# Banded attention and two feed-forward blocks on one core: score banks filled in pairs, PLAIN 6 to 5

## The chip, the core and the metric

The kernel runs on one core of a Trainium2 chip. The metric is the device time of one execution in microseconds. The core's engines run their own instruction lists side by side and meet at semaphores: TensorE (PE: matmuls and transposes; PEld is its weight load), VectorE (DVE), ScalarE (ACT), GpSimd (POOL) and SyncE (SP), which here only starts DMAs. Matmul results land in PSUM, which the kernel uses as eight banks of 512 fp32 columns (`PS[:, bank, column]`).

## The reference, cut

A net of three blocks on x of 512 x 1024 in fp32: a first mixer of differential attention and retention, then an mLSTM mixer and a feed-forward network (FFN), then windowed attention and a second FFN, then a norm.

```python
def window_attn_mixer(h, positions, w_in, sink, w_out):      # 16 query heads, 4 key heads, head size 64
    proj = h @ w_in
    q, k = rope(q, positions), rope(k, positions)             # q in 4 blocks of 128 rows
    scores = jnp.einsum('bcqhgd,bckhd->bchgqk', q, k_band) * (hd ** -0.5)   # a block and its neighbours
    scores = jnp.where(mask[None, :, None, None], scores, -jnp.inf)
    m = jnp.maximum(jnp.max(scores, axis=-1), sink_l)
    p = jnp.exp(scores - m[..., None])
    denom = jnp.sum(p, axis=-1) + jnp.exp(sink_l - m)
    out = jnp.einsum('bchgqk,bckhd->bcqhgd', p, v_band)
    return (out / denom...).reshape(B, S, Hq * hd) @ w_out

def swiglu(h, w_in, w_out):
    gate, up = h @ w_in[..., :D_FF], h @ w_in[..., D_FF:]     # D_FF = 2816
    return (jax.nn.silu(gate) * up) @ w_out

for i in range(2):
    x = x + (mlstm_mixer, window_attn_mixer)[i](rmsnorm(x, norm_mix_w[i]), ...)
    x = x + swiglu(rmsnorm(x, norm_ffn_w[i]), ffn_w_in[i], ffn_w_out[i])
```

## The kernel before, in words

**Precision.** Every fp32 product is made of three fp32r matmuls (`mm3`, `pair3`): each operand is split into a high part, which ScalarE copies (`WH`, `XH`, `TH`), and a low part, which VectorE subtracts (`WL`, `XL`, `TL`). A weight chunk comes by DMA into `RAW` and is split part by part: unit `w` (ScalarE, L1091) makes the high, unit `v` (VectorE, L1399) the low 512 columns. The same pair of steps turns a rotated query in `FT` into `FR`: `rr` on ScalarE, then the low half on VectorE.

**The order.** `make_plan` writes TensorE's steps in order and gives each other unit a place counted in those steps. `P.side(at, unit)` puts a unit at `at + SHIFT.get(unit, 0)`; `SHIFT` is a table of numbers by hand. `units()` sorts all by place, and every engine runs its own instructions of that one list in order, with waits for semaphores. A number in SHIFT therefore moves a unit on all engines that have a part in it.

**The FFNs.** Each FFN has 22 chunks of 256 gate and up columns. The first `PLAIN` of them are plain: two tiles (`fg`, `fu`) of four steps, six matmuls of 512 columns a step, 48 in all, and two evictions. From chunk PLAIN on a chunk is made in seven products of 12 matmuls of 256 columns, 84 in all (`seven`): a 2 x 2 block product with seven weight parts in place of four. Two of the parts are sums that VectorE makes (`vs`), one a negated copy (`ng`, ScalarE), one is added up by two DMAs from GpSimd's queue (`ws`). The partial sums are put together by `s1`, `s4`, `s6` on ScalarE and `s2`, `s3`, `s5`, `s6` on VectorE; `fmul` and `fl` finish the hidden values. The other operand needs sums and differences of x: `xn` saves x in `XN`, `ts` makes the sums, `th` splits them into `TH`, `TL`. Four products of the seven use them; three use x itself, and for these, after the last plain step, the six units `bs` overwrite XH (ScalarE) and XL (VectorE) in place: 0 to 3 for product 1, 4 and 5 for products 4 and 6. Product 5 needs a sum of partial results (`st`).

**The mLSTM's head steps.** `op(hd, i)` multiplies the states of head hd with the values, five matmuls of 258 columns (128x258, from `VF`, `FP`) that the trace records as ten; `op.0.0` is the first, and waits for VectorE's update of the states in `FP` (L1405). It stands among plain `fm` steps.

**Windowed attention.** It has 32 items n: head group `pr = n // 8`, query block `qb = n // 2 % 4`, half `g = n % 2`. An outer block (qb 0 or 3) sees 256 keys, an inner one 384. The stages of an item:
- `a1`: TensorE makes the scores of two heads into banks 2 and 3, six matmuls of 64 rows (`pair3`); VectorE evicts each bank with `tensor_tensor_reduce` (L1919), adding the band mask and taking the maximum.
- `a2`: ScalarE's exp (L1094), VectorE's reciprocal (L1928) and scaling (L1402).
- `a3`: TensorE transposes (L1009) into banks 4 and 5, ScalarE copies them into `VF`.
- `a4`, odd n only: TensorE multiplies with V into bank 6 (`128*64`), ScalarE copies to `G`.
- `mix`: splits `G` into `FR` for the output projection `o1`.

Before its first matmul `a1` waits for `scev 48 + 2n`, which is reached when item n-1 is evicted from both banks. Between the attention steps stand the remaining steps of the query projections (`fm`) and of the output projection (`o1`). The rotation of a query is `rq` (VectorE, three operations FT<-FT of 512 columns, after SP's four DMAs that swap the halves, L2099), then `rr`.

## Time and profile before

| | us |
|---|---|
| runs, lowest to highest | 1417.24 to 1420.42 |
| median of the runs | 1419.96 |
| the profiled execution | 1418.82 |
| its span | 1417.0 |
| TensorE busy | 1396.5 |
| VectorE busy | 943.8 |
| ScalarE busy | 701.0 |

The span is what the trace covers, 1.8 us less than the time of the same execution. Times inside the trace count from the span's start. A row of a timeline has start, duration, engine, source line, operation and buffers; an `x6` is six alike in one row, and the bracket at its end is the idle time ahead of it and who ended that. TensorE's records overlap, so two rows are compared by their starts. The kernel's stages in the span: the first mixer until 288 us, the mLSTM until 526, the first FFN until 874, windowed attention with its projections until 1058, the second FFN and the last norm to the end.

### The profile page before, as it was taken

To read this page: it belongs to the slowest core of one execution; us is meant where nothing else is said; L and a number is where in the kernel's file an instruction comes from. 1 tells how busy PE (TensorE), PEld (TensorE's weight loads), DVE (VectorE), ACT (ScalarE), POOL (GpSimd) and SP (SyncE) were. 2 spreads that over 40 slices of the span, in tenths; PEclk is the share of its full clock that TensorE was granted. 3 is DMA by queue.
4 is the path that set the end of the run, shared out by engine and by line. 5 is a ranking of instruction groups with operands and counts; after the bars stand their busy time and mean duration, and the time that the engine had idled before them with its cause. 6 is when DMAs were issued, how large, how long until landed. Compare 5 with 4: busy or idle time off the path is not lost.

```text
span 1417.0 us, 21057 instructions
## 1 busy us (share of the span) xinstructions
PE 1396.5 (99%) x8006; PEld 1186.1 (84%) x8006; DVE 943.8 (67%) x1939; ACT 701.0 (49%) x1409; POOL 109.9 (8%) x172
## 2 busy tenths in 40 slices
PE   9999999999999999999999999999999999999998
PEld 8777766887888888898899988866688898899987
DVE  6566655566577667883489754768667793488743
ACT  6655543445445353562356543568743563366533
POOL 0111001000000000110111000001000110111000
PEclk9999999999999999999999999999999999999999
DMA  7211111123132122553566523312022543567421
GB/s 252 93 60 60 61 60 60 45 90 123 60 99 80 60 89 77 147 130 106 142 152 157 131 82 115 112 53 83 31 89 77 147 121 114 132 156 171 116 93 68
DMA packets 44372, 144.99 MB, mean 102 GB/s; under 512 B 5297, under 2 KB 7985, under 8 KB 37361
## 3 DMA queue, kind: packets, MB, share of 16 engines
q1 hardware_dynamic: 34624, 126.61, 27.2%
q0 software_dynamic: 9216, 16.78, 7.0%
q8 instruction: 64, 1.05, 0.3%
q10 hardware_dynamic: 432, 0.27, 0.1%
q14 instruction: 36, 0.29, 0.1%
HBM read 138.78 MB, written 2.23 MB: 100 GB/s over the span
## 4 chain that ended last, share of the span: by engine, by line
PE 94%; DVE 3%; ACT 1%; issue 1%; DMA 1%; SPq 0%; POOLq 0%; DVEq 0%; POOL 0%; ACTq 0%
PE PS L718 91%; PE PS L1009 1%; PE PS L737 1%; DVE WL L1399 1%; DVE FT L1399 1%; DVE FT L1919 0%; DMA FT<-rows 0%; SPq L2099 0%; DMA FT<-FT 0%; PE PS L985 0%; ACT FT L1091 0%; DVE G L1399 0%; DVE FT L1405 0%; ACT L1091 0%; DVE FP L1405 0%
## 5 line engine op out<-in xcount | busy, mean ns | idle before, releaser
L1399 DVE TENSOR_TENSOR WL<-RAW,WH 128x512 fp32r<-128x512 f32 (+1 forms) x452 | 293.8, 675 | 95.5 <-ACT WH L1091 95.2
L718 PE MATMUL PS<-XH,WH 128*128 128x512 f32 (+1 forms) x952 | 340.3, 358 | 0.0
L718 PE MATMUL PS<-FR,WH 128*128 128x512 f32 (+1 forms) x1132 | 339.6, 383 | 0.7 <-DVE G L1399 0.7
L718 PE MATMUL PS<-XH,WL 128*128 128x512 f32 (+1 forms) x952 | 330.7, 347 | 0.0
L718 PE MATMUL PS<-XL,WH 128*128 128x512 f32 (+1 forms) x952 | 330.0, 347 | 0.0
L1091 ACT ACTIVATE WH<-RAW 128x512 fp32r<-128x512 f32 (+1 forms) x452 | 263.4, 612 | 133.2 <-PE PS L718 118.3
L718 PEld LDWEIGHTS PS<-FR,WH 128*128 128x128 f32 x1132 | 208.4, 188 | 42.0 <-issue 1.3
L718 PE MATMUL PS<-FR,WL 128*128 128x512 f32 (+1 forms) x566 | 216.0, 382 | 0.0
L718 PEld LDWEIGHTS PS<-XH,WH 128*128 128x128 f32 x952 | 179.6, 189 | 26.5 <-issue 5.8
L718 PEld LDWEIGHTS PS<-XH,WL 128*128 128x128 f32 x952 | 179.6, 189 | 23.3
L718 PEld LDWEIGHTS PS<-XL,WH 128*128 128x128 f32 x952 | 179.8, 189 | 20.8 <-issue 1.0
L718 PE MATMUL PS<-TH,WH 128*128 128x256 f32 x512 | 144.8, 283 | 2.0 <-DVE FT L1399 1.7
L718 PE MATMUL PS<-TH,WL 128*128 128x256 f32 x512 | 144.4, 282 | 0.0
L718 PE MATMUL PS<-TL,WH 128*128 128x256 f32 x512 | 144.3, 282 | 0.0
L718 PEld LDWEIGHTS PS<-FR,WL 128*128 128x128 f32 x566 | 106.4, 188 | 20.6
L1399 DVE TENSOR_TENSOR XT<-XT,PS 128x512 f32<-128x512 f32 (+1 forms) x58 | 38.7, 667 | 116.8 <-PE PS L718 116.8
L1091 ACT ACTIVATE FT<-FT 128x256 f32<-128x256 f32 (+3 forms) x97 | 40.1, 416 | 148.9 <-DVE FT L1399 82.1
L718 PEld LDWEIGHTS PS<-TH,WH 128*128 128x128 f32 x512 | 96.9, 189 | 2.9 <-DVE WL L1399 1.9
L718 PEld LDWEIGHTS PS<-TL,WH 128*128 128x128 f32 x512 | 96.6, 189 | 0.2
L718 PEld LDWEIGHTS PS<-TH,WL 128*128 128x128 f32 x512 | 96.5, 188 | 0.0
L1982 POOL TENSOR_TENSOR SC<-SC,MH 128x1 f32<-128x1 f32 (+3 forms) x39 | 40.0, 1024 | 713.5 <-DVE SC L1402 713.5
L1399 DVE TENSOR_TENSOR FT<-FT,PS 128x256 f32<-128x256 f32 x160 | 67.2, 420 | 32.3 <-PE PS L718 28.7
(150 smaller groups left out, 1842.5 us busy)
## 6 DMA issues: line engine op xcount, KB each, us to landing
RAW<-in_f_in SPq DMA_DIRECT2D x64, 256.0 KB, 5.1
RAW<-in_f_in SPq DMA_DIRECT2D x32, 512.0 KB, 4.1
RAW<-in_w_in SPq DMA_DIRECT2D x12, 1024.0 KB, 4.8
RAW<-in_m_in SPq DMA_DIRECT2D x12, 1024.0 KB, 4.8
RAW<-in_f_in SPq DMA_DIRECT2D x12, 1024.0 KB, 4.8
RAW<-in_f_oa SPq DMA_DIRECT2D x16, 768.0 KB, 4.6
RAW<-in_f_ob SPq DMA_DIRECT2D x16, 640.0 KB, 3.9
RAW<-in_f_in POOLq DMA_DIRECT2D x32, 256.0 KB, 5.4
```

Source lines behind the costliest of these rows:

```text
L718: return e.matmul(o, l, r, start=start, stop=stop, skip_group_check=True)
L737: t = e.transpose(PS[:, b, c128(i)], src(i), IDN)
L1009: t = e.transpose(PS[:, 4 + u, c128(k)], FT[:, 6 + 2 * (n % 3) + u, c128(k)], IDN)
L1091: return e.activation(o, i, f, scale=scale) if accum is None else e.activation(o, i, f, scale=scale, accum_out=accum)
L1399: return e.tensor_tensor(o, a, b, op)
L1982: return e.tensor_tensor(o, i, MH[:, 0:n], ALU.pow)
```

## The change

`PLAIN` goes from 6 to 5: in each FFN the sixth chunk is made in seven products, and 34 of the 44 chunks are so in place of 32. XN starts at slot 10 of FP in place of 12, the `bs` units follow the fifth chunk.

The score banks: the new function `a_at(n)` gives the columns of an item. Inner blocks keep 0 to 384. In outer blocks the even item takes columns 0 to 256 and the odd one 256 to 512 of the same banks. The odd item no longer waits for the even item's eviction but for the one before; VectorE evicts the even item only when the odd one's matmuls are done too.

`SHIFT` has some 200 numbers changed or added: the attention units, the weight parts `w`, `v` of chunks 38 to 44 and 73 to 91, `bs`, `vs`, and `op.0.0` one step later.

```diff
-PLAIN = 6
+PLAIN = 5
...
-    ("a1", 0): 0.5, ("a1", 6): 0.5, ("a1", 8): 0.5, ("a1", 9): 0.5, ("a1", 11): 0.5, ("a1", 15): 0.5, ("a1", 16): -1,
+    ("a1", 0): 1.25, ("a1", 1): 0.25, ("a1", 2): 1, ("a1", 3): 1, ("a1", 4): 1, ("a1", 6): 0.25, ("a1", 7): -0.75,
+    ("a1", 8): -0.5, ("a1", 9): -0.5, ("a1", 10): -0.5, ("a1", 11): 0.5, ("a1", 14): 0.5, ("a1", 15): 0.5,
...
+    def a_at(n):
+
+        if n // 2 % 4 in (1, 2):
+            return slice(0, 384)
+        return slice(256 * (n % 2), 256 * (n % 2) + 256)
...
             p.wait_ge("ropr", 4 + 2 * pr if pr else 2 + g)
-            p.wait_ge("scev", 48 + 2 * n)
+            p.wait_ge("scev", 48 + 2 * (n - 1 if a_at(n).start else n))
...
-            for t in pair3([PS[:, 2 + m, 0:kk.stop - kk.start] for m in range(2)],
+            o = a_at(n).start
+            for t in pair3([PS[:, 2 + m, o:o + kk.stop - kk.start] for m in range(2)],
...
-                p.wait_ge("sc", 48 + 2 * n + u + 1)
+                p.wait_ge("sc", 48 + 2 * (n + 1 if a_at(n).stop == 256 else n) + u + 1)
...
-                    out=FT[:, 6 + 2 * (n % 3) + u, 0:w], in0=PS[:, 2 + u, 0:w], in1=CO[:, mo:mo + w], scale=1.0,
+                    out=FT[:, 6 + 2 * (n % 3) + u, 0:w], in0=PS[:, 2 + u, a_at(n)], in1=CO[:, mo:mo + w], scale=1.0,
```

The edit lengthens the file, so that L718, L1399, L1402, L1405, L1919 and L1928 of before are L745, L1427, L1430, L1433, L1947 and L1956 of after.

VectorE at the seam of the first FFN, before, from the last weight parts of the plain stage. `FT<-PS,RB` is the eviction of the last plain tile, the `XL` rows are `bs`, `FT<-FT` is `fmul`, `FT<-FT,PS` are the sums of the first chunk of seven.

```order
L1399 TENSOR_TENSOR FP<-RAW 128x512
L1399 TENSOR_TENSOR WL<-FP,WH 128x512
L1399 TENSOR_TENSOR FT<-PS,RB 128x512
L1399 TENSOR_TENSOR XL<-FP,XH 128x256 x4
L1399 TENSOR_TENSOR XL<-FP,XH 128x4x256
L1405 SCALAR_TENSOR_TENSOR XL<-FP,XH 128x4x256
L1399 TENSOR_TENSOR WL<-RAW,WH 128x512
L1399 TENSOR_TENSOR FT<-FT 128x512
L1399 TENSOR_TENSOR FT<-FT,PS 128x256 x3
```

The same place after:

```order
L1427 TENSOR_TENSOR WL<-FP,WH 128x512
L1427 TENSOR_TENSOR XL<-FP,XH 128x256 x3
L1427 TENSOR_TENSOR FT<-PS,RB 128x512
L1427 TENSOR_TENSOR XL<-FP,XH 128x256
L1427 TENSOR_TENSOR XL<-FP,XH 128x4x256
L1433 SCALAR_TENSOR_TENSOR XL<-FP,XH 128x4x256
L1427 TENSOR_TENSOR FT<-FT 128x512
L1427 TENSOR_TENSOR FP<-RAW 128x512
L1427 TENSOR_TENSOR FT<-FT,PS 128x256
L1427 TENSOR_TENSOR WL<-RAW,WH 128x512
```

Three of the four small `bs` now stand ahead of the last eviction, and a sum of weight blocks (`FP<-RAW`) has moved behind them.

TensorE around items 8 to 11 of attention, before. `FR 128x256` are the scores of items 8 and 9, `FR 128x384` those of 10 and 11, `CO,FT` the transposes of item 8.

```order
L718 MATMUL PS<-XH,WL 128x512
L718 MATMUL PS<-FR 128x256 x12
L718 MATMUL PS<-XH,WH 128x512
L718 MATMUL PS<-XL,WH 128x512
L718 MATMUL PS<-XH,WL 128x512
L718 MATMUL PS<-XH,WH 128x512
L718 MATMUL PS<-XL,WH 128x512
L718 MATMUL PS<-XH,WL 128x512
L718 MATMUL PS<-FR 128x384 x6
L1009 MATMUL PS<-CO,FT 128x128 x4
L718 MATMUL PS<-FR 128x384 x6
```

After, the same items; the next scores (item 11) come after another such step and the transposes:

```order
L745 MATMUL PS<-XH,WL 128x512
L745 MATMUL PS<-FR 128x256 x12
L745 MATMUL PS<-XH,WH 128x512
L745 MATMUL PS<-XL,WH 128x512
L745 MATMUL PS<-XH,WL 128x512
L745 MATMUL PS<-XH,WH 128x512
L745 MATMUL PS<-XL,WH 128x512
L745 MATMUL PS<-XH,WL 128x512
L745 MATMUL PS<-FR 128x384 x6
L745 MATMUL PS<-XH,WH 128x512
L745 MATMUL PS<-XL,WH 128x512
```

A projection step has moved from ahead of item 8 to between items 10 and 11. The wait inside the `x12` of items 8 and 9 does not show in the order; it is gone for item 9 by the diff above.

VectorE ahead of items 8 and 9, before: `FT<-FT x3` is `rq.5`, `FR<-FT,FR` the low half of query part 5 (`rr.5`), `FR<-G,FR` is `mix`, and the ISA rows are the evictions of L1919.

```order
L1399 TENSOR_TENSOR FR<-FT,FR 128x512
L1399 TENSOR_TENSOR WL<-RAW,WH 128x512 x2
L1399 TENSOR_TENSOR FR<-G,FR 128x512 x2
L1399 TENSOR_TENSOR FT<-FT 128x512 x3
L1399 TENSOR_TENSOR WL<-RAW,WH 128x512
L1399 TENSOR_TENSOR FR<-FT,FR 128x512
L1399 TENSOR_TENSOR WL<-RAW,WH 128x512
L1919 ISA FT,SC<-PS,CO,SC 128x256
```

After:

```order
L1427 TENSOR_TENSOR WL<-RAW,WH 128x512 x2
L1427 TENSOR_TENSOR FT<-FT 128x512 x3
L1427 TENSOR_TENSOR FR<-FT,FR 128x512
L1427 TENSOR_TENSOR FR<-G,FR 128x512 x2
L1427 TENSOR_TENSOR FR<-FT,FR 128x512
L1427 TENSOR_TENSOR WL<-RAW,WH 128x512
L1947 ISA FT,SC<-PS,CO,SC 128x256
```

The low half of part 4 and the two `mix` have moved from ahead of the rotation `rq.5` to between it and the low half of part 5.

TensorE at `op.0.0`, before (`VF,FP`), and after it. Between the steps of plain matmuls:

```order
L718 MATMUL PS<-XL,WH 128x512
L718 MATMUL PS<-XH,WL 128x512
L718 MATMUL PS<-VF,FP 128x258 x5
L718 MATMUL PS<-XH,WH 128x512
L718 MATMUL PS<-XL,WH 128x512
```

After, with one more step of six ahead:

```order
L745 MATMUL PS<-XL,WH 128x512
L745 MATMUL PS<-XH,WL 128x512
L745 MATMUL PS<-XH,WH 128x512
L745 MATMUL PS<-XL,WH 128x512
L745 MATMUL PS<-XH,WL 128x512
L745 MATMUL PS<-XH,WH 128x512
L745 MATMUL PS<-XL,WH 128x512
L745 MATMUL PS<-XH,WL 128x512
L745 MATMUL PS<-VF,FP 128x258 x5
```

One projection step of six matmuls has changed places with `op.0.0`.

## Rows read from the trace of the kernel before

**Rows 1.** The page: busy time by engine, and the chain that ended last.

```profile
PE 1396.5 (99%) x8006; PEld 1186.1 (84%) x8006; DVE 943.8 (67%) x1939; ACT 701.0 (49%) x1409; POOL 109.9 (8%) x172
...
PE 94%; DVE 3%; ACT 1%; issue 1%; DMA 1%; SPq 0%; POOLq 0%; DVEq 0%; POOL 0%; ACTq 0%
```

**Rows 2.** Windows: length, then busy us (records) by engine, granted clock, DMA.

```profile
538.40:592.90 54.50, 54.50 (x243) 45.17 (x242) 44.77 (x64) 24.13 (x40) 2.80 (x3) 1.00 0.37 106
592.90:643.30 50.40, 50.27 (x422) 50.06 (x421) 43.08 (x80) 30.10 (x60) 6.20 (x7) 1.00 0.51 129
...
907.10:1025.10 118.00, 110.81 (x727) 78.19 (x726) 89.29 (x276) 85.77 (x248) 13.31 (x64) 1.00 0.19 59
```

**Rows 3.** Waits, 895 to 1030 us: total us, times, longest.

```profile
PE PS L718 <- DVE SC L1919: 4.0, 5, 1.1
```

**Rows 4.** Windows of one plain chunk's length and one of seven products.

```profile
549.40:560.30 10.90, 10.90 (x50) 9.02 (x49) 10.13 (x14) 4.07 (x7) 0.00 (x0) 1.00 0.28 97
...
603.00:613.00 10.00, 10.00 (x86) 10.00 (x86) 8.64 (x17) 5.96 (x12) 1.74 (x2) 1.00 0.67 159
```

**Rows 5.** VectorE's timeline at the seams of both FFNs (start, duration).

```profile
593.74 1.42 DVE L1399 TENSOR_TENSOR XL<-FP,XH 128x256 fp32r<-128x256 f32 x4
595.46 1.23 DVE L1399 TENSOR_TENSOR XL<-FP,XH 128x1024 fp32r<-128x1024 f32 x1 [0.29 <-ACT XH L1091]
596.60 1.22 DVE L1405 SCALAR_TENSOR_TENSOR XL<-FP,XH 128x1024 fp32r<-128x1024 f32 x1
...
1130.04 1.29 DVE L1399 TENSOR_TENSOR WL<-RAW,WH 128x512 fp32r<-128x512 f32 x2
```

**Rows 6.** TensorE's timeline where product 5 starts in the second FFN.

```profile
1132.29 0.28 PE L718 MATMUL PS<-XH,WL 128*128 128x256 f32 x1
1132.70 0.36 PE L718 MATMUL PS<-TH,WH 128*128 128x256 f32 x1
```

**Rows 7.** Timeline of TensorE and VectorE at `op.0.0`.

```profile
344.10 0.39 PE L718 MATMUL PS<-XH,WL 128*128 128x512 f32 x1
...
346.14 2.45 PE L718 MATMUL PS<-VF,FP 128*128 128x258 f32 x10 [1.65 <-DVE FP L1405]
...
344.18 1.92 DVE L1405 SCALAR_TENSOR_TENSOR FP<-FT,SC,PS 128x256 f32<-128x256 f32 x4
```

**Rows 8.** TensorE's timeline in attention: the items and transposes that wait.

```profile
909.84 0.62 PE L718 MATMUL PS<-FR 64*128 64x256 f32 x6 [0.28 <-DVE SC L1919]
...
944.86 0.62 PE L718 MATMUL PS<-FR 64*128 64x256 f32 x6 [0.23 <-DVE FR L1399]
946.57 0.62 PE L718 MATMUL PS<-FR 64*128 64x256 f32 x6 [1.09 <-DVE SC L1919]
...
950.85 0.79 PE L718 MATMUL PS<-FR 64*128 64x384 f32 x6 [0.77 <-DVE SC L1919]
...
979.93 0.79 PE L718 MATMUL PS<-FR 64*128 64x384 f32 x6 [0.78 <-DVE SC L1919]
...
991.90 1.52 PE L718 MATMUL PS<-VF 128*64 128x256 f32 x12 [0.87 <-ACT VF L1091]
...
998.75 0.62 PE L718 MATMUL PS<-FR 64*128 64x256 f32 x6 [1.10 <-DVE SC L1919]
...
1020.85 0.66 PE L1009 MATMUL PS<-CO,FT 128*128 128x128 f32 x4 [1.03 <-DVE FT L1402]
...
1024.07 1.08 PE L718 MATMUL PS<-VF 128*64 128x256 f32 x8 [0.53 <-ACT VF L1091]
```

**Rows 9.** VectorE's timeline ahead of and at items 8 and 9.

```profile
941.40 2.02 DVE L1399 TENSOR_TENSOR FT<-FT 128x512 f32<-128x512 f32 x3 [0.92 <-DMA FT<-FT]
...
944.11 0.69 DVE L1399 TENSOR_TENSOR FR<-FT,FR 128x512 fp32r<-128x512 f32 x1
...
945.62 0.48 DVE L1919 CUSTOM_DVE_ANT_0 FT<-PS,CO,SC 128x256 f32<-128x256 f32 x1 [0.22 <-PE PS L718]
...
947.34 0.48 DVE L1919 CUSTOM_DVE_ANT_0 FT<-PS,CO,SC 128x256 f32<-128x256 f32 x1 [0.82 <-PE PS L718]
```

More of the change, by code:

```diff
@@ L44 @@
 SHIFT = {
[15 rows of a table removed]
-    ("mix", 0): -1, ("mix", 1): -1, ("mix", 2): 5.5, ("mix", 3): 1.5, ("mix", 5): 1, ("mix", 6): 0.5, ("mix", 7): 1,
-    ("mix", 8): 2, ("mix", 9): -1, ("mix", 10): 1.5, ("mix", 11): 0.5, ("mix", 12): 4.5, ("mix", 13): 4.5,
[22 rows of a table removed]
-    ("sc", 13): 1, ("sc", 15): 1, ("tab", 0): 0.5, ("tab", 1): 0.5, ("tab", 2): 1, ("tab", 3): 1, ("tab", 5): 2,
-    ("tab", 6): -1, ("tab", 8): -0.5, ("tab", 9): -1, ("tab", 10): -0.5, ("tab", 12): -2, ("tn", 0): -0.5,
[10 rows of a table removed]
[15 rows of a table added]
+    ("dc", 1): 7, ("dc", 2): 1, ("dc", 3): 1, ("fmul", 3): -0.5, ("fmul", 4): 0.5, ("fmul", 22): -1, ("fmul", 25): -1,
[4 rows of a table added]
+    ("hs", 4): 1, ("hs", 5): 2.5, ("hs", 7): 2, ("mix", 0): -1, ("mix", 1): -1, ("mix", 2): 5.5, ("mix", 3): 1.5,
+    ("mix", 5): 1, ("mix", 6): 0.5, ("mix", 7): 1, ("mix", 8): 2, ("mix", 9): -1, ("mix", 10): 1.5, ("mix", 11): 0.5,
+    ("mix", 12): 4.5, ("mix", 13): 4.5, ("mix", 16): 2, ("mix", 17): 2, ("mix", 18): 1.5, ("mix", 19): 2,
+    ("mix", 20): -1, ("mix", 21): -1, ("mix", 22): -1, ("mix", 23): -1, ("mt", 0, 0): 1.5, ("mt", 0, 1): 3.5,
[23 rows of a table added]
+    ("tab", 2): 1, ("tab", 3): 1, ("tab", 5): 2, ("tab", 6): -1, ("tab", 8): -0.5, ("tab", 9): -1, ("tab", 10): -0.5,
[24 rows of a table added]
     ("wt", 4): -0.5, ("wt", 5): -2, ("wt", 6): -4.5, ("wt", 7): 1, ("wt", 8): 2.5, ("wt", 9): 1.5, ("wt", 10): 0.5,
[2 rows of a table removed]
[2 rows of a table added]
 }
```

114 rows, old and new, of the table SHIFT are left out of this document.

## The prediction

> **What bounds the kernel now.** I read the page first. TensorE is busy for 1396.5 of 1417.0 us, and the chain that ended last is TensorE's for 94% [rows 1]; VectorE, the next engine, is busy 67% of the time. So an edit counts only if it takes work off TensorE, takes one of TensorE's few waits away, or makes a new one. The second view is the table of windows. In the first FFN five plain chunks take 54.50 us and the five chunks of seven products behind them 50.40 us, and in both TensorE hardly stops, at a granted clock of 1.00; in the attention stretch, 907 to 1025 us, it is busy for 110.81 of 118.00 us [rows 2]. There lie 7.2 of the at most 20.5 us of idle time that the whole page has. The third view is the waits between 895 and 1030 us: 4.0 us in 5 waits for VectorE's evictions of scores (L1919) [rows 3]; the rest are single waits, of which the larger follow below. Most of what this change can do lies in them.
>
> **One plain chunk fewer per block.** By the windows a plain chunk holds TensorE for 54.50 / 5 = 10.90 us. In the ten microseconds from 603.0, TensorE issued 86 matmuls of 256 columns [rows 4]; a record lasts 0.28 us, so that two of them reach in from outside, and 84, which is one chunk of seven products, take 10.00 us. The table's 50.40 / 5 = 10.08 us contains idle time of its own at the seam (50.40 less 50.27 us busy). I take 10.03 us, 0.87 us less per chunk, twice: **-1.74 us**. This is the certain term, since neither stage waits for data. The Trainium skill, "TensorE: Matmul & The Clock Gate", section "Back-to-back issue gap", speaks against it: it gives a sustained spacing of about 131 ns for 512 columns and 81 ns for 128. By that a plain chunk would take an estimated 48 x 131 ns = 6.3 us and one of seven products at least 84 x 81 ns = 6.8 us, so that the exchange would lose 0.5 us or more each. The rows do not agree: these fp32r matmuls are 227 ns (10.90 / 48) and 119 ns (10.00 / 84) apart, and the measurement decides.
>
> The other engines carry the chunk of seven easily once it runs: VectorE is busy for 8.64 of the 10.00 us [rows 4]. But a plain chunk asks up to 10.13 of 10.90 us of it [rows 4], and five plain chunks now have to hold what six held: the weight parts, the differences of x for the products (`xn`, `ts`, `th`), and the first parts for seven products. The stage is 5 x 10.90 = 54.5 us long instead of 65.4 us.
>
> **The seams.** After the last plain step the six copies `bs` turn XH and XL. On VectorE they run from 593.74 to 597.7 us: four of 0.35 us, a pause of 0.29 us for ScalarE, and two of 1.15 us from start to start [rows 5]. Block 2 repeats it, with two weight parts behind the copies at 1130.04, and there TensorE waits: its product 5 starts 0.41 us instead of 0.12 us behind the matmul ahead [rows 6], 0.3 us lost. In block 1 nothing is lost. In the changed order of block 1 three of the small copies stand ahead of the eviction of the last plain tile and the fourth behind it (the order of VectorE at the first seam); product 1 needs the fourth. The eviction starts 0.6 us behind TensorE's last plain matmul and takes 0.61 us, the fourth copy 0.35 us and its semaphore some 0.1 us: I put 0.4 us of wait there, 0.1 us at product 5, and take away 0.2 us of a later wait of the same kind: +0.3 us. In block 2 one weight part (0.61 us, half of the two at 1130.04 with their end) now stands between the copies, so the wait of 0.3 us becomes 0.6 us: +0.3 us. Together **+0.6 us**. The bounds: 0 if ScalarE, not VectorE, ends last as in rows 5, and +2.0 us if VectorE enters each seam one weight part and one difference (0.6 us each) late; I take the value near the low end since rows 4 and 5 show VectorE with a few tenths of slack there.
>
> **The first head step of the mLSTM, `op.0.0`.** TensorE ends a matmul issued at 344.10 and starts the next at 346.14 us, 1.65 us idle, for VectorE's four updates of FP (344.18, 1.92 us) [rows 7]. Those themselves started when their inputs came, so they don't move. The change puts six matmuls of 512 columns ahead of the waiting step (the order of TensorE at `op.0.0`). They use a weight part and a bank that the trace shows ready before 343.2 us, and take 6 x 0.227 = 1.36 us: **-1.36 us**, all of it idle time now. Bounds: 0 if the step's weight part is late, -1.6 us at most.
>
> **Attention.** Before, each item of scores waits until the two banks are read. Items 8 and 9: scores start at 944.86, VectorE reads them from 945.62 to 946.44 (0.41 us each) [rows 9], and only then, at 946.57, item 9 starts, 1.09 us idle; items 24 and 25 the same, 1.10 us at 998.75 [rows 8]. Item 1 loses 0.28 us at 909.84, though an FFN step stands between it and item 0. Now the two items of an outer block fill both halves of the banks back to back: -2.5 us. VectorE must start later, since the even item's eviction waits for the odd item's scores: 0.55 us (six matmuls) later, after which it reads both without a pause (4 x 0.41 = 1.63 us). It ends at 944.86 + 0.76 + 0.55 + 1.63 = 947.8 us where it ended at 948.15, so nobody behind it is late. The Trainium skill, "PSUM — Partial Sum Buffer", section "PSUM bank collisions raise a hardware error", is the reason for this second wait: two engines may not touch one bank at once, even in different columns. Without it the even eviction could start 0.55 us sooner; no run here shows that.
>
> Inner blocks keep their waits, but are placed otherwise. Item 11's 0.77 us (950.85) [rows 8] gets an FFN step of 1.36 us ahead of it in place of a transpose: -0.7 us. Item 20's 0.78 us (979.93) goes with a similar step: -0.8 us, but item 21 behind it then stands with only transposes ahead and meets its eviction: +0.65 us. Item 10 stands one FFN step behind item 9, and the later eviction of the pair reaches it: +0.35 us. Of the last heads, item 30's transposes wait 1.03 us for VectorE's scaling at 1020.85 and its product with V 0.53 us at 1024.07; an output step of 2.3 us now fills the first, and I let half of the second remain and 0.5 us return elsewhere: -0.75 us. TensorE's wait of 0.87 us for ScalarE at 991.90 [rows 8] keeps its chain and stays.
>
> The new wait that I expect is at item 8. It needs query part 5. VectorE makes its rotation when the swapped halves have landed (941.40, 2.02 us), then the low half of it (944.11, 0.69 us, behind ScalarE's high half) [rows 9], and TensorE starts 0.23 us late already. In the changed order the low half of part 4, two of `mix` and the low half of part 5 follow the rotation (the order of VectorE ahead of items 8 and 9): 0.6 + 2 x 0.6 + 0.6 = 2.4 us where 1.4 us stood (943.42 to 944.80), and TensorE comes there one FFN step (1.36 us) sooner but with a transpose and a product with V more, about the same time. So item 8 waits about 1.0 us, +0.8 us net. Sum: -2.5 - 0.7 - 0.8 + 0.65 + 0.35 - 0.75 + 0.8 = -2.95, **-3.0 us**. Bounds: -4.0 us when every wait named shrinks as the durations from start to start allow, and -1.0 us when VectorE, busy 89.29 of 118.00 us here, is everywhere a weight part later.
>
> **Sum:** -1.74 + 0.6 - 1.36 - 3.0 = -5.5 us. The profiled execution took 1418.82 us (span 1417.0), the median of the runs is 1419.96, 1.1 us above it. 1418.82 - 5.5 + 1.1 = 1414.4; I say **1414.5 us**.
>
> **Rivals.**
> 1. *The waits move and do not go.* The pair removes waits of TensorE for VectorE, but VectorE has the same evictions and its weight parts are re-placed to other gaps; each part 0.6 us late costs TensorE as much. For it: almost 76% of VectorE is taken in this stretch, and the low halves of rotated queries stand close before their use [rows 9]. Against it: evictions of an outer block are only 0.41 us each and a pause of 0.82 us stands ahead of item 9's at 947.34 [rows 9]. Then attention gives 0 to -1, the rest -2.5 and a further +0.5 at the seams: 1418.0 us. Chance 0.29.
> 2. *Slower, by VectorE in the shortened plain stage.* Six weight groups, differences and evictions of 65.4 us must fit into 54.5. If it enters the first chunk of seven products more than 2 us late, each of the products 2 to 6 waits for a weight part of 0.6 us: up to 5 x 0.6 = 3.0 us in each block, and the attention pair's 2.4 us chain adds 1.5 us. Against it: VectorE is busy for 44.77 of 54.50 us, and recovers 10.0 - 8.6 = 1.4 us per chunk. It decides from a backlog of 2 us in both blocks, with attention's gain eaten: -3.1 + 6.0 + 1.5 = +4.4 us over the median, 1424.4 us. Chance 0.09.
> 3. *Only the arithmetic.* Attention gives what the two clean waits of items 9 and 25 are worth (-2.2) and loses 0.8 at item 8, and the seams cost 1 us: -1.74 + 1.0 - 1.36 - 1.4 = -3.5, which is 1416.4 us. Chance 0.17, counted as faster.
>
> **How the numbers follow.** Forecast 0.45, rivals 0.29, 0.09, 0.17. The range goes from the sum of the low bounds (-1.74 + 0 - 1.6 - 4.0 = -7.3, so 1412.6), widened to 1411.5 for the crumbs among the re-placed steps, up to 1419.5, which holds rival 1 with its upper half. A measurement of this kernel tells 0.2%, 2.8 us, from no change. Under 1417.1 is faster: 0.45 + 0.17 = 0.62, less a little for their upper ends, 0.60; the same 0.31; above 1422.8 slower, 0.09.
>
> **What would show it.** Right: no wait of TensorE for L1919 (then L1947) of a microsecond at items 9 and 25; a new one of about 1 us for FR at item 8; the idle 1.65 us at 346 down to about 0.3; 0.4 us at the first product 1 of block 1; each FFN 0.6 us shorter net. Wrong: windows in which VectorE is busy over 95% around either seam, with TensorE waiting for WL; waits for L1919 at items 10, 11, 21 that together are over 3 us; or an attention stretch still 118 us long.

## The result and the profile after

| | us |
|---|---|
| before, median of 6 runs (1416.42 to 1420.42) | 1417.81 |
| after, median of 6 runs (1409.80 to 1411.88) | 1410.60 |
| ratio, 95% interval | 0.9945, 0.9935 to 0.9956 |
| profiled execution before, its span | 1418.82, 1417.0 |
| span of the profiled execution after | 1408.9 |

The kernel is faster by 7.2 us (6.3 to 9.2 by the interval). The forecast was 5.5 us under the median of the runs before, 1414.5 us, range 1411.5 to 1419.5: right in direction, and the time lies 0.9 us below the range. The three runs shown ahead of the prediction had their median at 1419.96; with three more it is 1417.81, so that 2.1 of the 3.9 us by which 1414.5 missed are the base, and the rest is the size of the change. Counted from 1417.81 the same range would be 1409.4 to 1417.4 and would hold 1410.6.

The page after, answering [rows 1]:

```profile
PE 1393.2 (99%) x8078; PEld 1187.5 (84%) x8078; DVE 949.4 (67%) x1955; ACT 706.9 (50%) x1421; POOL 113.9 (8%) x176
```

The windows after of the attention stretch, of the last four plain chunks of the first FFN and of the ten microseconds behind them, answering [rows 2]:

```profile
905.67:1017.83 112.16, 109.09 (x727) 77.98 (x726) 88.28 (x274) 85.17 (x247) 13.82 (x64) 1.00 0.19 62
536.90:580.60 43.70, 43.70 (x196) 36.22 (x194) 38.71 (x55) 20.69 (x34) 2.81 (x3) 1.00 0.37 106
580.60:590.60 10.00, 9.94 (x82) 9.65 (x81) 9.57 (x18) 7.70 (x16) 1.78 (x2) 1.00 0.43 98
```

The attention stretch goes from item 0's scores to the output step behind item 31 in both; it was 117.99 us and is 112.16 us, with the same 727 matmul records. TensorE's idle time there fell from 7.2 to 3.1 us, and its busy time from 110.8 to 109.1 us.

TensorE's waits after, 893 to 1022 us, answering [rows 3] (total us, times, longest):

```profile
PE PS L745 <- DVE SC L1947: 0.9, 2, 0.6
PE PS L745 <- ACT G L1119: 0.7, 1, 0.7
PE PS L745 <- ACT VF L1119: 0.5, 1, 0.5
PE PS L1037 <- ACT VF L1119: 0.3, 1, 0.3
PE PS L1037 <- DVE FT L1430: 0.2, 1, 0.2
PE PS L745 <- DVE FR L1427: 0.2, 1, 0.2
```

The five waits for score evictions (4.0 us) are two (0.9 us). The spans of the two traces differ by 8.1 us. By stage, from the start of the same step in both traces, the time went here:

| stage | forecast | by the two first traces |
|---|---|---|
| `op.0.0` | -1.36 | -1.43 |
| first FFN | -0.57 | -0.25, and +0.27 at a wait for the positions |
| attention | -3.0 | -5.8 |
| second FFN | -0.57 | -0.6 |
| sum | -5.5 | -7.8 |

So the term that was far off is attention's: 5.8 us where 3.0 were forecast. The first FFN gave 0.3 us less than forecast in this trace. The experiments take attention apart.

### The profile page after: what moved, and what is told of

It is laid out like the page before. It is cut to its first block, busy times and chain, and to the rows that moved or that the text cites. A ratio compares the mean times of both kernels' runs of the same rounds, so it can differ in the third digit from the quotient of the medians.

```text
span 1408.9 us, 21258 instructions
## 1 busy us (share of the span) xinstructions
PE 1393.2 (99%) x8078; PEld 1187.5 (84%) x8078; DVE 949.4 (67%) x1955; ACT 706.9 (50%) x1421; POOL 113.9 (8%) x176
## 4 chain that ended last, share of the span: by engine, by line
PE 93%; DVE 3%; ACT 1%; DMA 1%; issue 1%; SPq 0%; POOLq 0%; DVEq 0%; POOL 0%; ACTq 0%
PE PS L745 90%; PE PS L764 1%; PE PS L1037 1%; DVE WL L1427 1%; DMA FT<-in_pos 1%; DVE FT L1427 1%; DMA FT<-rows 0%; DVE FT L1947 0%; DVE FR L1427 0%; PE PS L1012 0%; DVE G L1427 0%; DVE FT L1433 0%; ACT L1119 0%; ACT FT L1119 0%; DVE FT L1430 0%
## 5 line engine op out<-in xcount | busy, mean ns | idle before, releaser
L1427 DVE TENSOR_TENSOR WL<-RAW,WH 128x512 fp32r<-128x512 f32 (+1 forms) x452 | 293.2, 673 | 88.4 <-ACT WH L1119 88.0
L745 PE MATMUL PS<-FR,WH 128*128 128x512 f32 (+1 forms) x1132 | 339.5, 383 | 0.7 <-DVE G L1427 0.7
L745 PE MATMUL PS<-XH,WH 128*128 128x512 f32 (+1 forms) x944 | 334.6, 354 | 0.1
L745 PE MATMUL PS<-XH,WL 128*128 128x512 f32 (+1 forms) x944 | 324.7, 344 | 0.0
L745 PE MATMUL PS<-XL,WH 128*128 128x512 f32 (+1 forms) x944 | 324.0, 343 | 0.0
L745 PEld LDWEIGHTS PS<-FR,WH 128*128 128x128 f32 x1132 | 208.3, 188 | 42.1 <-DVE G L1427 1.1
L745 PE MATMUL PS<-FR,WL 128*128 128x512 f32 (+1 forms) x566 | 215.7, 381 | 0.0
L745 PEld LDWEIGHTS PS<-XH,WH 128*128 128x128 f32 x944 | 177.9, 188 | 27.0 <-issue 7.9
L745 PEld LDWEIGHTS PS<-XH,WL 128*128 128x128 f32 x944 | 178.0, 189 | 22.0
L745 PEld LDWEIGHTS PS<-XL,WH 128*128 128x128 f32 x944 | 178.2, 189 | 19.6 <-issue 1.0
L745 PE MATMUL PS<-TH,WH 128*128 128x256 f32 x544 | 153.8, 283 | 2.7 <-DVE FT L1427 2.3
L745 PE MATMUL PS<-TH,WL 128*128 128x256 f32 x544 | 153.2, 282 | 0.0
L745 PE MATMUL PS<-TL,WH 128*128 128x256 f32 x544 | 153.1, 281 | 0.0
L745 PEld LDWEIGHTS PS<-FR,WL 128*128 128x128 f32 x566 | 106.4, 188 | 20.5
L1427 DVE TENSOR_TENSOR XT<-XT,PS 128x512 f32<-128x512 f32 (+1 forms) x58 | 38.7, 667 | 118.2 <-PE PS L745 118.2
L745 PEld LDWEIGHTS PS<-TH,WH 128*128 128x128 f32 x544 | 102.9, 189 | 3.6 <-DVE WL L1427 2.6
L745 PEld LDWEIGHTS PS<-TL,WH 128*128 128x128 f32 x544 | 102.6, 189 | 0.2
L745 PEld LDWEIGHTS PS<-TH,WL 128*128 128x128 f32 x544 | 102.4, 188 | 0.0
L1427 DVE TENSOR_TENSOR FT<-FT,PS 128x256 f32<-128x256 f32 x170 | 71.2, 419 | 32.9 <-PE PS L745 29.2
```

Of the source, the lines that this page charges most:

```text
L745: return e.matmul(o, l, r, start=start, stop=stop, skip_group_check=True)
L1427: return e.tensor_tensor(o, a, b, op)
```

## Experiments

All kernels ran beside the kernel before on the same chip in groups; the medians of before were 1417.7, 1417.2, 1418.3, 1417.6 and 1418.3 us. "Stretch" is attention's, as above, and like the waits beside it is read from one trace of each kernel. Where TensorE's clock fell to 1.2 GHz inside the stretch (e1, e2, e3, e5, e11, e14 and e18), the stretch holds what that cost; the last section has the rows.

| kernel | median us | before of its group | stretch us | item 0's transposes, item 8: TensorE's wait us |
|---|---|---|---|---|
| before | | | 117.99 | 0, 0.23 |
| after | 1410.60 | 1417.81 | 112.16 | 0.23, 0.20 |
| e1_ffn_only | 1416.72 | 1417.67 | 118.68 | 0, 0 |
| e2_attn_only | 1415.03 | 1417.67 | 116.16 | 1.31, 2.08 |
| e3_no_pair | 1421.45 (one run) | 1417.67 | 124.06 | 0, 0.33 |
| e5_pair_only | 1426.08 (one run) | 1417.67 | 125.70 | 1.31, 0 |
| e9_after_again | 1409.91 | 1417.24 | 112.31 | 0.23, 0.38 |
| e10_loads_later | 1411.15 | 1417.24 | 112.11 | 0.23, 0.17 |
| e7_pos_early | 1408.14 | 1417.24 | 112.58 | 0.23, 0.60 |
| e6_seam | 1410.85 (one run) | 1417.24 | 112.17 | 0.23, 0.20 |
| e11_attn_and_op | 1414.01 | 1418.30 | 115.63 | 0.95, 1.99 |
| e13_attn_again | 1415.14 | 1418.30 | 114.65 | 1.31, 1.42 |
| e12_best | 1409.73 | 1418.30 | 113.21 | 0.23, 0.19 |
| e8_plain5_only | 1426.39 | 1418.30 | 117.13 | 0, 0 |
| e15_clear_swaps | 1412.16 | 1417.58 | 112.99 | 0.23, 1.28 |
| e14_two_dmas_more | 1413.95 | 1417.58 | 116.18 | 1.32, 1.89 |
| e16_final | 1408.24 | 1417.58 | 112.25 | 0.23, 0.17 |
| e17_fetch_moved | 1418.94 | 1418.25 | 112.03 | 0.32, 0.19 |
| e18_fetch_on_swap | 1414.10 | 1418.25 | 115.41 | 0.51, 2.09 |

### The halves of the change

FFN alone:

```diff
 PLAIN = 5
-    ("a1", 0): 1.25, ...            # a1 to a4, rq, rr, mix 16 on, w and v 73 to 82, op 0 0: numbers of before
-        return slice(256 * (n % 2), 256 * (n % 2) + 256)
+        return slice(0, 256)
```

> PLAIN 5 with the changed numbers of SHIFT for the FFNs; attention, its banks and the head step as before. Theory: the FFNs are worth what the two traces say between their stage borders, -0.25 us in the first (-0.87 of arithmetic, 0.3 at product 1, 0.3 at a later product 5, a little of an old wait gone) and -0.6 in the second, -0.9 in all (1416.9 beside a before of 1417.8), with the in_pos wait 0.3 us longer: -0.6. Rival: the shorter plain stage also moved attention's side work to better moments and so made part of the 5.8 us: then this run is 2 us or more faster than before, and its attention stretch shorter than 118.0 us.

Attention alone, the other way round (`PLAIN = 6`, the other numbers of before):

> PLAIN 6, FFNs and head step as before; only the banks in pairs and the re-placed attention units. Theory: the whole of attention's gain, 118.0 - 112.2 = 5.8 us, stands by itself: about 1412.0 beside 1417.8, attention stretch 112.2 us. Rival: it needs the FFN's part; then the stretch is over 114 us.

The FFN half is 0.95 us faster than before (ratio 0.9993, 0.9984 to 1.0003, so that no change is not excluded), and its attention stretch is not shorter: the theory holds. The attention half gained 2.6 us (0.9981, 0.9971 to 0.9990) instead of 5.8. Its stretch is 116.16 us and has two waits that the changed kernel lacks, 1.31 us at item 0's transposes and 2.08 us at item 8. The parts do not add up: 0.95 + 2.64 + 1.4 for `op.0.0` are 5.0 us, the whole is 7.2.

### Pair and placement

```diff
-        return slice(256 * (n % 2), 256 * (n % 2) + 256)
+        return slice(0, 256)
-                p.wait_ge("sc", 48 + 2 * (n + 1 if a_at(n).stop == 256 else n) + u + 1)
+                p.wait_ge("sc", 48 + 2 * n + u + 1)
```

> The changed kernel, with every item in columns 0 to 256 or 384 and the waits of before (each item waits until the previous one is evicted), in the changed order. Theory 1, the pair is worth a wait of 1.1 us and 0.2 us of common start for each of the eight outer pairs: 8 x 1.3 = 10 us slower than the changed kernel, about 1421. Rival, the gain is the placement's: 1 to 3 us slower, 1412 to 1414.

The pair alone has SHIFT and PLAIN of before, with `a_at` and the waits of after:

> The kernel before with the banks in pairs alone (a_at and the two waits), nothing placed anew. Theory 1: the waits of items 9 and 25 go (2.2 us) with 0.2 us each for the common start, items 1 and 17 and the later ones, which stand apart from their partners, give little or lose, since the even eviction now waits for the odd scores: -2.6 us, up to +2 where partners stand far apart. So between 1415 and 1419, attention stretch 115.4 to 118 us. Rival: nearly all of the 5.8 us: stretch under 113.5 us.

Without the pair the changed placement costs 11.9 us more (124.06 against 112.16), near the 10 of theory 1. Of these 8.9 us are TensorE's idle time (11.97 against 3.07) and 3.0 its busy time (112.09 against 109.09), which holds a fall of the clock at 945.2. TensorE's waits of that kernel, 893 to 1030 us:

```profile
PE PS L745 <- DVE SC L1947: 10.0, 9, 1.4
```

The pair without the placement loses too, 125.70 us, where 115.4 to 118 was expected: theory 1 had it the wrong way. Of the 7.7 us over before, 4.3 are idle time (11.48 against 7.19) and 3.4 busy time (114.22 against 110.81): the granted clock is 0.50 from 1023.5 us to the end of the stretch. Its waits, 893 to 1035 us:

```profile
PE PS L1016 <- DVE FT L1409: 6.2, 5, 2.0
PE PS L724 <- DVE SC L1926: 3.0, 5, 0.9
```

Where partners stand apart (items 22 and 23, 30 and 31 of before), VectorE stops at the even item's eviction until the odd scores come, with the scaling of the item before queued behind it. The transposes then wait: 1.96 us in this kernel at 993.64 and again at 1022.85.

```profile
993.64 0.88 PE L1016 MATMUL PS<-CO,FT 128*128 128x128 f32 x6 [1.96 <-DVE FT L1409]
...
1022.85 0.93 PE L1016 MATMUL PS<-CO,FT 128*128 128x128 f32 x6 [1.96 <-DVE FT L1409]
```

So either half of the attention edit loses 6 to 8 us by its stretch, and both together gain 5.8. Each half ran once, and without the falls of the clock each would lose some 4 to 5 us (an estimate from the idle and busy times above). This wait behind VectorE's queue is what the prediction left out when it called the second wait harmless. With the placement of after the longest wait of a transpose in the stretch is 0.35 us, though items 22 and 23, 30 and 31 stand apart there too.

### Is the changed kernel's trace typical?

> The changed kernel once more, beside the next three. The attention half alone gained only 2.6 us where the two first traces say 5.8: there item 0's transposes waited 1.3 us and item 8 waited 2.1 us, against 0.2 and 0.2 us in the changed kernel's trace, and VectorE's rotations rq.3 and rq.5 ahead of them waited 2.0 and 2.9 us for the swapped halves to land, against 0.6 and 1.0. Theory A, landing times differ from one execution to the next, and the first trace of the changed kernel caught short ones: the wait for the swaps in this trace is anywhere between those of the two, and the median of the runs is 5 to 7 us under before. Theory B, the FFN half or the head step change what is in flight there: this trace shows 0.2 and 0.2 us again, and the median is 7 us under before.

Theory B: the stretch is 112.31 us with 0.23 and 0.38 us of waits, and the median 7.3 us under before. The FFN half or the head step does change something in attention, and five variants of the changed kernel with the same pairs (e6, e7, e10, e12, e16) repeat the short waits, 0.6 us or less at either place.

The first guess was the loads next to the swaps (SyncE runs its DMAs in the order of the units; the loads of weight chunks are 1 MB each):

```diff
-            if q == 0 and nxt < len(chunks):
+            if q == {76: 1, 78: 3}.get(j, 0) and nxt < len(chunks):
                 load_weights(nxt)
```

> The changed kernel; SyncE starts the 1 MB loads of weight chunks 77 and 79 one unit later, so that they no longer stand just ahead of the swap of rq.3 and just behind the swap of rq.5. Nothing else moves. Theory A, the load's data and the swaps' share the DMA engines: the swaps land in 2.0 us, rq.3 and rq.5 wait under 0.7 us, item 0's transposes and item 8 wait under 0.3 us together, 0 to 3 us faster than the changed kernel run beside it. Rival: the waits belong to VectorE's order (low halves behind mix), and nothing changes.

Nothing changed in attention (112.11 us; the median of 1411.15 is 1.2 us above e9's, and the trace has a fall of the clock at 731.2), but the test was half a test: the load of chunk 77 stayed ahead of the swap, since no other DMA lay between the two places. The load of chunk 79 did move, and the swap of rq.5 landed in 2.0 us as before.

> The changed kernel with PLAIN 6 and the FFNs placed as before: attention's pairs and placement with the head step. Attention's gain was 5.8 us inside the changed kernel (twice), 2.3 us where it stood alone. If the missing FFN part makes the difference (other neighbours in flight for the swaps' DMAs), item 0's transposes wait 1.3 us and item 8 about 2 us again and the time is 4 us under before. If it was one unlucky setting of the run, the waits are 0.2 and 0.2 us and the time is 7.2 - 0.9 = 6.3 us under before.

> The attention-only kernel a second time, unchanged, on the chip of the others. If its waits of 1.3 us at item 0's transposes and 2.1 us at item 8 belong to the program, they come back, with stragglers among the swaps' DMAs (landing 3.9 to 4.8 us after issue), and the median is 2.6 us under before. If they belong to the chip or the execution, they change, and the median moves to 5 to 6 us under before.

Both PLAIN 6 kernels have the waits again, 0.95 and 1.99, 1.31 and 1.42 us, and gain 4.3 and 3.2 us. They belong to the program, and so not to the head step, which e11 has. In their traces the last part of the swap of rq.5 lands late. The four swap DMAs of e11_attn_and_op and of after (duration of issue, then issue to landing):

```profile
L2121 SPq DMA_DIRECT2D FT<-FT x4: 507/590/592, 933.4 to 935.2; - x4
...
DMA to landing us min/median/max: 1.9/2.0/3.8
```

```profile
L2127 SPq DMA_DIRECT2D FT<-FT x4: 507/591/592, 932.8 to 934.6; - x4
...
DMA to landing us min/median/max: 1.9/2.0/2.0
```

### What delays the swap

```diff
-            if q == 0 and nxt < len(chunks):
+            if q == {76: 3, 78: 3}.get(j, 0) and nxt < len(chunks):
```

> The kernel with attention's pairs and placement, the head step and PLAIN 6; SyncE starts the 1 MB load of chunk 77 only after the swap of rq.3 (before: just ahead of it) and that of chunk 79 after the swap behind rq.5. Theory, the loads make the swaps land late and these make item 0 and item 8 wait: the swaps land in 2.0 to 2.4 us, VectorE's waits ahead of rq.3 and rq.5 are under 1 us, TensorE's under 0.3 us, and attention is 3 us shorter: 1414.0 less 3, about 1411. Rival, the waits are VectorE's own order: no change, 1414.

```diff
-            e.dma_start(DIST[:, 0:1152], A["dist"]).then_inc(sems["st1"], 16)
+            for c in range(0, 1152, 384):
+                e.dma_start(DIST[:, c:c + 384], A["dist"][:, c:c + 384]).then_inc(sems["st1"], 16)
```

> The same kernel with the loads where they were; one early load of a table is cut in three, so that two DMAs more lie ahead of attention, as with PLAIN 5 (three loads take the place of one in the sixth chunk). Theory, the number of DMAs ahead decides on which DMA engines a swap's pieces fall and whether they fall behind the load's: the swaps land as in the changed kernel (3.5 to 4.2 and 2.0 us) and the time is about 1411. Rival, it has nothing to do with the number: landings and waits as before, 1414.

With both loads really behind the swaps (still PLAIN 6), item 0's wait fell from 0.95 to 0.23 us and item 8's from 1.99 to 1.28 us, the time from 1414.0 to 1412.2. The swap of rq.3 landed in at most 2.9 us instead of 4.4. So the load is a part, but not all: the swap of rq.5 still took up to 3.1 us, with its load 8 us away. The number of DMAs did nothing (116.18 us).

What remained is in the DMA view. In e11, 935.2 to 937.2 us, by queue (packets, MB, share), and then the changed kernel from 931.5 to 933.5 us:

```profile
q1 hardware_dynamic: 145, 0.26, 66.8%
q8 instruction: 1, 0.02, 4.7%
```

```profile
q8 instruction: 1, 0.02, 3.0%
issues: line engine op xcount, KB each, median us to landing
FT<-FT SPq DMA_DIRECT2D x2, 64.0 KB, 2.0
```

Queue q8 moves 64 packets of 16 KB in the kernel before, 65 in the one after: with 16,012 TensorE instructions that is one for 250, so these are taken to be TensorE's instruction fetches. In e11 one starts at 936.2 us, with the swap (issued 933.4 to 935.8) in flight; in the changed kernel it starts at 932.3 us and moves alone. PLAIN 5 puts 36 matmuls and 36 weight loads more ahead of attention, and so moves the fetches. The test:

```diff
-                for i in range(14):
-                    mm(PS[:, 7, 0:128], ONE[:, :], ONE[:, :], True, True)
+                for i in range(32):
+                    n = 128 if i < 10 else 8
+                    mm(PS[:, 7, 0:n], ONE[:, :], ONE[:, 0:n], True, True)
```

> Attention's pairs and placement, the head step and PLAIN 6, as e11; the warm-up matmuls at the very start, whose results nothing uses, are 32 instead of 14 (18 x 4 = 72 instructions more), most of them 8 columns wide so that they end at about the same time. Theory, TensorE's instruction fetch delays swaps in flight: its packets now start about 5 us sooner against attention's work, at 896 and 931 us, the swap of rq.5 lands in 2.0 us instead of 3.8, that of rq.3 in at most 4.2 instead of 4.4, item 0's transposes and item 8 wait 0.2 and 0.2 us instead of 0.95 and 1.99, and the time is 3 us under e11's 1414.0: 1411. Rival, something else of the FFN: waits and time as in e11.

```diff
-                for i in range(14):
-                    mm(PS[:, 7, 0:128], ONE[:, :], ONE[:, :], True, True)
+                for i in range(3):
+                    mm(PS[:, 7, 0:512], ONE[:, :], ONE[:, 0:1].to_broadcast([128, 512]), True, True)
```

> The changed kernel with 3 warm-up matmuls of 512 columns instead of 14 of 128 (44 instructions fewer, about the same time). Theory: the fetch that starts at 932.3 us starts 3 to 4 us later, at about 936, while the last part of rq.5's swap (issued 932.8 to 935.2) is in flight: it lands 3 us or more after issue instead of 2.0, VectorE waits about 2 us for it instead of 0.94, item 8 waits about 1.2 us instead of 0.20: 1 us slower than the changed kernel in the attention stretch, 113.2 us. Rival: unchanged, 112.2 us.

The warm-up of e17 took 13.8 us instead of 5.7, the matmuls behind it ran slowly too, and the kernel was 10 us behind e11 by then, which is why its time is bad (1418.9; not the 1411 expected). So its time shows nothing of the fetch, and its attention stretch must: 112.03 us, PLAIN 6 and all, against 115.63. Of the 3.6 us, 2.1 are idle time of TensorE and 1.5 its busy time, since e11's clock fell behind the wait. e18 is the mirror: the changed kernel with a fetch at 937.0 us has 115.41 us instead of 112.16 (1.9 of idle time, 1.4 of the clock), where 113.2 was expected, and is 4.2 us under the before of its group where the changed kernel is 7.2 under. The plan near attention is the same in either as in its partner. TensorE's timeline at item 8 in e11, e17 and e18:

```profile
943.49 0.98 PE L739 MATMUL PS<-FR 64*128 64x256 f32 x12 [1.99 <-DVE FR L1421]
```

```profile
951.10 0.98 PE L739 MATMUL PS<-FR 64*128 64x256 f32 x12 [0.19 <-DVE FR L1422]
```

```profile
944.32 1.07 PE L745 MATMUL PS<-FR 64*128 64x256 f32 x12 [2.09 <-DVE FR L1427]
```

The chain is VectorE's rotation of part 5, which waits for the swap: 0.94 us in after, 2.73 in e11, 2.83 in e18. The landing of the four DMAs in e18 reads 1.9/2.0/3.9 us, in e17 1.9/2.0/2.0. That the fetch delays the swap's last part is shown by moving it both ways, and the other traces agree: in the six where a q8 packet starts 1.1 us behind the issue of that part (e2, e11, e13, e14, e15, e18) it lands 3.1 to 3.9 us after issue, in the other thirteen in 2.0 us. The least, 3.1, is e15's, whose load is out of the way; in the other five the 1 MB load is issued 0.6 us behind the part, so that the 1.8 us of e11 are not the packet's alone. The four DMAs in e15:

```profile
L2121 SPq DMA_DIRECT2D FT<-FT x4: 507/590/592, 932.6 to 934.4; - x4
...
DMA to landing us min/median/max: 1.9/2.0/3.1
```

Why one 16 KB packet holds up one part by 1.1 us or more (a shared DMA engine is the natural guess) was not measured.

### The plain stage, the seams and the positions

> The kernel before with PLAIN 5 and no number of SHIFT changed. The rival of a VectorE too late in the shortened plain stage is put to the test without the hand placement. If VectorE has slack (busy 45 of 54.5 us), the 1.74 us of arithmetic come with at most 1 us more of waits than with the placement: 0 to 1 us faster than before. If it has none, products 1 to 6 of the first chunk of seven wait for weight parts, 2 to 6 us in all: 1 to 4 us slower than before, and the windows around 580 show VectorE over 95% busy.

Slower by 8.1 us (ratio 1.0056, 1.0042 to 1.0070), twice the worst that was expected. It is rival 2 of the prediction in kind, come true without the hand placement: VectorE is late at the seam, though two long waits make the loss and not five of 0.6 us. Two falls of the clock, at 594.9 and 738.2, are part of the time of the execution traced. The ten microseconds from 583 us (VectorE busy for 9.45), then TensorE's waits from 530 to 600 us:

```profile
583.00:593.00 10.00, 6.51 (x53) 6.13 (x51) 9.45 (x17) 7.06 (x15) 1.78 (x2) 1.00 0.61 145
```

```profile
PE PS L718 <- DVE XL L1399: 2.3, 1, 2.3
PE PS L718 <- DVE WL L1399: 1.9, 1, 1.9
```

The changed numbers of SHIFT for the FFNs are therefore worth 9 us (e8 against e1): PLAIN 5 pays only with them.

The seam's own waits were tried with `("bs", 0, 3): -0.5` and `("v", 43, 2): 1` in SHIFT:

> The changed kernel; bs.0.3 ahead of the eviction of the last plain tile, and the low part 2 of chunk 43 behind the sum s3 it stood ahead of. Theory: product 1 of chunk 40 no longer waits (its start to the next product's 1.43 us instead of 1.75: -0.3 us), product 5 of chunk 42 neither (-0.3 us): the first FFN 0.6 us shorter by the trace. Rival: product 1 waits for ScalarE's copies, which end at the same time, and the later wait only moves to a product behind it: under 0.2 us.

The rival's size holds (under 0.2 us), and its second half. Product 1 no longer waited, but product 5 of the same chunk waited 0.21 us instead, and product 5 of chunk 43 0.27 us. From the first FFN's norm to chunk 54, the first of its second half, it takes 171.17 us against 171.20. Here a wait that was filled came back a few products later.

The positions:

```diff
-        def tab(n):
-            if n == 0:
+        def fmul(n):
+            if n == 11:
                 e.dma_start(FT[:, 11, :].bitcast(I32), A["pos"]).then_inc(sems["pos"], 16)
```

> The changed kernel; SyncE starts the load of the positions one chunk (10 us) earlier. VectorE waits 3.2 us for it at 728.9 and TensorE 2.0 us behind it at 730.7, in both kernels. Theory: the wait is the load's 7 us of flight and goes entirely: 1.9 us faster than the changed kernel, TensorE's wait at 730.7 under 0.2 us. Rival: VectorE's backlog there is due anyway; under 0.5 us.

As the theory says: 1408.14 against 1409.91 for the changed kernel beside it, where TensorE waited 1.98 us (the row below is after's), and no wait of TensorE between 700 and 760 us is left.

```profile
730.73 0.36 PE L745 MATMUL PS<-TH,WH 128*128 128x256 f32 x1 [1.98 <-DVE FT L1427]
```

Two attempts to fill what is left in attention. `("a4", 17)` without its 0.5 and `("a4", 21): -1` on top of e7:

> The changed kernel with the positions loaded a chunk earlier, the product of item 17 ahead of the scores of item 21 and an output step ahead of the product of item 21. The last two stand against the two largest waits that are left in attention, 0.56 us at 978.19 and 0.75 us at 987.09. Theory: each wait of TensorE in this stretch can be filled with ready work: 1.3 us less than with the positions alone (1408.1), about 1406.9, ratio to before 0.9925. Rival: ScalarE's copies and VectorE's scaling behind them come later by what TensorE gains, and transposes of items 20 to 23 wait instead: 1408 or more.

The wait of item 21 went, but the output step put ahead of item 21's product waited 1.93 us itself, for a weight part that VectorE makes only at 984.67, behind a rotation: 1409.73, 8.6 us under its before, between the changed kernel (7.3 in e9) and e7 (9.1), and not the 1406.9 expected. With only the first of the two, and the loads behind the swaps:

> The changed kernel with the positions a chunk earlier, the product of item 17 ahead of the scores of item 21, and the loads of chunks 77 and 79 behind the swaps. Positions alone gave 1408.1. Theory: 0.6 us less for item 21 (its wait of 0.56 us was gone in the kernel before this), 0.2 to 0.5 us less for the swaps: about 1407.2, ratio to before 0.9925. Rival: what is gained at item 21 is waited for at the next transposes, 1408.

1408.24 us, ratio 0.9931 (0.9919 to 0.9944); TensorE then waits 1.50 us for ScalarE at item 21's product instead of 0.75, so that the gain at item 21 is given back: the rival's time holds, though the wait is at the product and not at the next transposes. The swap of rq.3, now ahead of its load, lands in 2.0 us instead of 3.5 to 4.2, and the 0.23 us at item 0's transposes stay. e7 and e16 cannot be told apart (1408.14 and 1408.24). Both beat the kernel before by over 9 us, and e7 beats the changed kernel beside it by 1.8.

## Why the prediction was wrong, and where it was right

**PLAIN.** Right. -1.74 us of arithmetic, +0.6 us at the seams: e1 gives 0.95 us by medians. The second FFN is 0.6 to 0.7 us shorter in every trace with PLAIN 5 and the placement. The first, from its norm to chunk 54, takes 171.47 us before (171.1 to 171.6 in all eight traces with PLAIN 6) and 171.20 in the first trace after (170.7 to 171.3 in the ten such traces, 170.7 in six), so -0.3 to -0.8 us. Plain chunks still take 10.92 us (43.70 / 4). Where I expected a wait at the seam it was, if smaller: the last three matmuls of product 1 start 0.34 us behind those ahead instead of 0.12 us, and the next one 0.22 us behind, so 0.3 us lost of the 0.4 forecast. After, TensorE at the first seam:

```profile
583.02 0.28 PE L745 MATMUL PS<-XH,WL 128*128 128x256 f32 x1
583.36 0.39 PE L745 MATMUL PS<-XH,WH 128*128 128x256 f32 x1
583.58 0.28 PE L745 MATMUL PS<-XL,WH 128*128 128x256 f32 x1
```

**`op.0.0`.** Right: 1.65 us idle in [rows 7] became 0.31, the start itself at 346.08 against 346.14.

```profile
346.08 2.45 PE L745 MATMUL PS<-VF,FP 128*128 128x258 f32 x10 [0.31 <-DVE FP L1433]
```

**Attention.** The terms one by one, answering [rows 8]:

| term | forecast | measured |
|---|---|---|
| items 1, 9, 25 no longer wait | -2.5 | -2.47 |
| item 11 | -0.7 | -0.77 |
| item 20, item 21 | -0.8, +0.65 | -0.78, +0.56 |
| item 10 | +0.35 | +0.30 |
| last heads | -0.75 | -1.03 |
| item 8 | +0.8 | -0.03 |
| item 0's transposes, item 21's product | none | +0.23, -0.12 |
| TensorE's busy time (starts of the score items) | none | -1.7 |

Two terms failed. First, one was missing from the sum: an item of scores that stands alone takes 0.55 us or more from its start to that of the next step, and two in a pair take 0.91 us together. The prediction put this at nothing. Before, the step behind item 9, which starts at 946.57 [rows 8]; then after, items 8 and 9 (941.11) and the steps behind them:

```profile
947.12 0.50 PE L718 MATMUL PS<-XH,WH 128*128 128x512 f32 x1
```

```profile
941.11 0.98 PE L745 MATMUL PS<-FR 64*128 64x256 f32 x12 [0.20 <-DVE FR L1427]
942.02 0.50 PE L745 MATMUL PS<-XH,WH 128*128 128x512 f32 x1
943.98 0.79 PE L745 MATMUL PS<-FR 64*128 64x384 f32 x6 [0.30 <-DVE SC L1947]
```

Six of the eight pairs stand side by side after (items 22 and 23, 30 and 31 do not): 6 x (2 x 0.55 - 0.91) = 1.1 us. The first matmul of 512 columns behind such an item holds its place for 0.33 us (942.02 to 942.35) instead of 0.23, and there are fewer such changes of shape now; how the other 0.6 us divide between these and waits too short to be listed was not taken apart. The trace counts all of it as busy time (110.81 to 109.09 us); I had looked only at the idle column. It was to be read before: 946.57 to 947.12 is 0.55 us for six matmuls, while after six more right behind add 0.36.

Second, item 8. The low half of part 5 ends 2.5 us behind the rotation (938.6 to 941.1 us), as worked out. But the rotation starts 4.77 us earlier than before (936.63 against 941.40, [rows 9]) and TensorE is ready only 3.7 us earlier (940.9 against 944.6). The stretch itself starts 1.4 us earlier; within it the rotation comes 3.3 us sooner and TensorE 2.3. The prediction had held the rotation where it was, and had put a transpose and a product more ahead of TensorE. By the trace the same 40 transposes and 40 product matmuls stand between the stretch's start and item 8 in both kernels, and only six projection matmuls fewer. So its "about the same time" was wrong for both engines:

```profile
936.63 2.02 DVE L1427 TENSOR_TENSOR FT<-FT 128x512 f32<-128x512 f32 x3 [0.94 <-DMA FT<-FT]
```

The chain was rightly named as the edge: with a fetch at the wrong place item 8 waits 2.0 and 2.1 us in e11 and e18. Its slack was misjudged by about a microsecond.

**The range.** Its low end had -4.0 us for attention as the most, "every wait named shrinks". Waits were all it knew, and the measured -5.8 lies beyond it. And the base was put 1.1 us above the profiled execution on three runs, while the median of six lies 1 us below it. Without that the time would be inside the range, with attention's term still half its size: the two errors add up, and either alone would have been held.

**Rivals.** The first (waits move and don't go) is not this kernel, but it is what e12, e16 and e6 did to the next attempts. The second is e8: the price was real, 8 us, and only the placement kept it away. The third counted on a loss of 0.8 us at item 8 and 1 us at the seams, and neither came.

## What to carry to other kernels

Count what an isolated group of instructions costs on the bottleneck engine from start to start, not only its idle time: put steps of one shape side by side. A wait added to an in-order queue costs what is queued behind it: sharing the banks lost time here until the pairs were placed as pairs. When an edit moves time in a stage that it does not touch, look at what else is in flight there, the instruction fetches too, and test it by shifting them with instructions at the start.
